# Layer 1 of a two-layer trunk: FFN columns of the context groups placed beside the latents' attention, output projections respread, tanh gates

### What does this kernel compute?

```python
D_MODEL = 1024; GQA_HEADS = 16; GQA_KV_HEADS = 4; WINDOW = 128
FFN_HIDDEN = -(-8 * D_MODEL // (3 * 256)) * 256
...
def trunk_layer(x, cond, layer, common, mix, ctx_kv):
    mod_w, mod_b, norm_g, w_gu, w_down = common
    m = jax.nn.silu(cond) @ mod_w + mod_b
    sh1, sc1, g1, sh2, sc2, g2 = jnp.split(m[:, None, :], N_MOD, axis=-1)
    h = rms_norm(x, norm_g[0]) * (1 + sc1) + sh1
    if layer % 2 == 0:
        mixed, kv = mixer_conv_diff(h, mix, layer, ctx_kv)
    else:
        mixed, kv = mixer_window_gqa(h, mix, ctx_kv)
    x = x + g1 * rms_norm(mixed, norm_g[1])
    h = rms_norm(x, norm_g[2]) * (1 + sc2) + sh2
    gate, up = jnp.split(h @ w_gu, 2, axis=-1)
    f = (jax.nn.silu(gate) * up) @ w_down
    x = x + g2 * rms_norm(f, norm_g[3])
    return x, kv
```

### What was edited?

- The second half of the latents' layer-0 FFN is pulled one unit at every other step, through the attention of both context groups, rather than at every step of the first. Its hidden values go to another part of the buffer `M`.
- The first output projection (`out_a`) and the norm behind it (`na`) are walked beside the second group's attention; the second (`out_b`) runs behind that attention with the latents' norm `ns`.
- Sixteen columns of layer 1's FFN (columns 0 to 7 of groups 0 and 1) are walked beside the latents' projections (four of them) and the latents' attention (twelve); column 8 of group 0 follows at its end. The latents' gates for columns 0 to 10 come together behind their norm.
- Weight pieces are fetched in the order that this needs: columns 0 to 3 three times, 4 to 7 twice, layer 1's output projection once per group.
- In 23 gates, ScalarE computes tanh(x/2) in place of SiLU, and VectorE forms (tanh + 1) times the gate in place, then half of that times the up half. For context groups the first is done in `opened` within the column; for the latents' layer-0 gates it is done ahead of the up half.
- Eight adds of the latents' layer-0 norm move from GpSimd to VectorE.

The diff, cut: the programs of ScalarE and VectorE follow the same order as that of TensorE and are left out here.

```diff
@@ -251,7 +251,7 @@
-            return r1(15424 + i * 512, 512) if i < 2 else M[:, 0, (i + 6) // 2 if i < 10 else 3, :].bitcast(BF16)[:, (i % 2) * 512:(i % 2) * 512 + 512]
+            return r1(15424 + i * 512, 512) if i < 2 else M[:, j // JH, (i + 6) // 2 if i < 10 else 3, :].bitcast(BF16)[:, (i % 2) * 512:(i % 2) * 512 + 512]
...
@@ -319,6 +319,16 @@
+    def gu_pass(l, j, g):
...
+        if l == 0:
+            return (1, True) if g == 2 else (0, g == 1)
+        if j < 4:
+            return g, True
+        if j < 8:
+            return (1, True) if g == 2 else (0, g == 1)
+        return 0, g == 2
...
@@ -360,12 +370,28 @@
-    plan_gu(0, JH, JC, 1)
+    plan_gu(0, JH, 20, 1)
+    plan(("out", 1, 0, 0), 4096, wout_d[1][0])
+    plan_gu(0, 20, 21, 1)
+    plan(("out", 1, 1, 0), 4096, wout_d[1][1])
+    plan_gu(0, 21, JC, 1)
...
-    plan_out(1, 0)
-    plan_qkv(1)
...
-    plan_ffn(1)
+    plan_gu(1, 0, 2, 0)
+    plan(("q", 1, 0, 1), 4096, wq1_d[0])
+    plan_gu(1, 2, 3, 0)
+    plan(("q", 1, 1, 1), 4096, wq1_d[1])
+    plan_gu(1, 3, 4, 0)
+    for i in range(2):
+        plan(("kv", 1, i, 1), 2048, wkv1_d[i])
+    plan_gu(1, 4, 8, 0)
+    plan_gu(1, 0, 4, 1)
+    plan_out(1, 2)
+    plan_gu(1, 8, JH, 0)
+    plan_gu(1, 0, 4, 2)
+    plan_gu(1, 4, 8, 1)
+    plan_dn(1, 0, 0)
+    plan_ffn(1, JH)
...
@@ -376,7 +402,12 @@
-    POOL_ADDS = ("f", 0, 2)
+    OUT_A = (1, 2, 1, 2, 1, 1, 1, 0, 0, 0, 0, 0, 0, 0, 0, 0)
+    OUT_B_NORMS = (4, 1, 1, 1, 1, 1, 1, 2)
+    PS_NORMS = (0, 1, 1, 1, 2, 1, 1, 1, 2, 2, 2, 2, 2, 2)
+    TANH = {(1, j, g) for j in range(8) for g in range(2) if j >= 4 or g == 1} | {(0, j, 2) for j in range(JH, JC)}
+    S1_COLUMNS = {i: jg for i, jg in zip([i for i in range(16) if i % 4 != 3],
+                                         [(j, g) for g in range(2) for j in range(4, 8)] + [(j, 1) for j in range(4)])}
...
@@ -482,20 +513,20 @@
-            wv = piece(("gu", l, j, passes(l, g)[0]), 256)
+            wv = piece(("gu", l, j, gu_pass(l, j, g)[0]), 256)
...
-            p, last = passes(l, g)
+            p, last = gu_pass(l, j, g)
...
-            h_proj(bu[:, 0:W], ("up", l, g, j), wview(tag, 256), 128, ("b", l, g), hT[:, g], 0, W, *([("used", tag)] if g == last else []))
...
-        def gate_up(l, j, g):
-            gate(l, j, g, (0, 1, 2, 3, 4, 5))
-            up(l, j, g, (0, 1, 2, 3, 4, 5))
+            h_proj(bu[:, 0:W], ("up", l, g, j), wview(tag, 256), 128, ("b", l, g), hT[:, g], 0, W, *([("used", tag)] if last else []))
...
+        def gate_up(l, j, g, pool=(0, 1, 2, 3, 4, 5)):
+            gate(l, j, g, pool)
+            up(l, j, g, pool)
...
@@ -505,20 +536,20 @@
-                m = e.matmul(bk[:, 0:W], wv[:, j, :], hid(l, j, g, W), start=j == 0, stop=j == JH - 1)
+                m = e.matmul(bk[:, 0:W], wv[:, j, :], hid(l, half * JH + j, g, W), start=j == 0, stop=j == JH - 1)
...
-                    pool = (0, 1, 2, 3, 4, 5) if half == 0 else (5, 6, 7)
+                    pool = (0, 1, 2, 3, 4, 5) if half == 0 else (5, 6)
...
-                    down(0, half, 2, c, (0, 1, 2, 3, 4, 5) if half == 0 else (5, 6))
+                    down(0, half, 2, c, (0, 1, 2, 3, 4, 5) if half == 0 else (5,))
...
@@ -898,54 +929,59 @@
+            yield
...
-        pa, pb, ps = proj1(0, (0, 1, 2, 3, 4, 5)), proj1(1, (0, 1, 2, 3, 4, 5)), proj1(2, (5, 6, 7))
+        pa, pb, ps = proj1(0, (0, 1, 2, 3, 4, 5)), proj1(1, (0, 1, 2, 3, 4, 5)), proj1(2, (0, 1, 2, 3, 4, 5))
...
-        out_a, out_b, out_s = mixed_out(1, 0, (5,), (7,)), mixed_out(1, 1, (5,), (7,)), mixed_out(1, 2, (0, 1, 2, 3, 4, 5), (7,))
+        out_a, out_b, out_s = mixed_out(1, 0, (5, 6), (7,)), mixed_out(1, 1, (0, 1, 2, 3, 4, 5), (7,)), mixed_out(1, 2, (0, 1, 2, 3, 4, 5), (7,))
+        for i, _ in enumerate(attn1(0)):
+            pull(fs, 1 - i % 2)
+        na = norms(("m", 1, 0), ("b", 1, 0), 0, 512, (6,))
+        for i, _ in enumerate(attn1(1)):
+            if i % 2 == 0:
+                pull(fs, 1)
+            else:
+                pull(out_a, OUT_A[i // 2])
+                pull(na, 2 if i // 2 >= 6 else 0)
+        pull(na, NORM_UNITS)
...
-        for i, _ in enumerate(attn1(0)):
-            pull(fs, 1)
-        na = norms(("m", 1, 0), ("b", 1, 0), 0, 512, (6,))
...
-        for i, _ in enumerate(attn1(1)):
-            if i < 15:
-                pull(ns, 1 if i % 2 else 2)
-                pull(out_a, 1)
-            else:
-                pull(na, 1 if i == 15 else 0)
-                pull(ps, 0 if i % 5 == 4 else 1)
+        for c in range(8):
+            pull(out_b, 1)
+            pull(ns, OUT_B_NORMS[c])
+        pull(out_b, 1)
+        gate_up(1, 0, 0)
+        pull(ns, 5)
+        gate_up(1, 1, 0)
+        pull(ns, NORM_UNITS)
+        for n in range(14):
+            pull(ps, 1)
+            pull(nb, PS_NORMS[n])
+            if n in (3, 7):
+                gate_up(1, 2 + n // 4, 0)
+        pull(ps, 1)
+        pull(nb, NORM_UNITS)
...
-        pull(ps, 14)
...
-            pull(out_b, 1)
-            pull(na, 2)
-            pull(nb, 1 if i >= 11 else 0)
-        pull(na, NORM_UNITS)
...
-        for c in range(8):
+            if i in S1_COLUMNS:
+                gate_up(1, *S1_COLUMNS[i], (5, 6, 7))
+            if i == 16:
+                gate_up(1, 8, 0, (5, 6, 7))
...
+        for c in range(9):
...
-            pull(nb, 1)
-        for j in range(4):
-            gate_up(1, j, 0)
-            pull(out_s, 1)
-            pull(nb, 2)
-        pull(nb, NORM_UNITS)
-        for j in range(4):
-            gate_up(1, j, 1)
-            pull(ns, 3)
-        for g in range(2):
-            gate_up(1, 4, g)
-            pull(ns, 5)
-        pull(ns, NORM_UNITS)
-        for j in range(5):
+        for j, g in ((8, 1), (9, 0), (9, 1), (10, 0)):
+            gate_up(1, j, g)
+            pull(ns, 5 if j < 10 else NORM_UNITS)
+        for j in range(3):
...
-        for j in range(5, JH):
-            for g in range(3):
-                gate_up(1, j, g)
+        gate_up(1, 10, 1)
+        for j in (8, 9, 10, 3, 4, 5, 6, 7):
+            gate_up(1, j, 2)
...
@@ -1087,8 +1123,6 @@
-                if l == 1 and g == 0:
-                    w.wait_ge(*ready(("dn", 0, 1, 2, 7)))
...
@@ -1104,6 +1138,9 @@
+            if (l, j, g) in TANH:
+                e.activation(out=t[:, 0:W], in_=PS[key][:, 0:W], func=AF.Tanh, bias=0.0, scale=0.5).then_inc(*ACT_DONE.mark(key + ("silu",)))
+                return
...
@@ -1438,8 +1480,6 @@
-            if key == POOL_ADDS:
-                return
...
@@ -1608,9 +1648,24 @@
+        def opened(l, j, g):
...
+            x0, W = span(l, g)
+            kg = ("gate", l, g, j)
+            ks = kg + ("silu",)
+            w.wait_ge(*ready(ks))
+            e.scalar_tensor_tensor(TA[ks][:, 0:W], TA[ks][:, 0:W], 1.0, PS[kg][:, 0:W], ALU.add, ALU.mult).then_inc(*DVE_DONE.mark(ks + ("gate",), ("free", kg)))
...
+            if (l, j, g) in TANH:
+                if g < 2:
+                    opened(l, j, g)
+                w.wait_ge(*ready(ku))
+                w.wait_ge(*ready(ks + ("gate",)))
+                e.scalar_tensor_tensor(hid(l, j, g, W), TA[ks][:, 0:W], 0.5, PS[ku][:, 0:W], ALU.mult, ALU.mult).then_inc(*DVE_DONE.mark(("hid", l, g, j), ("free", ku), ("free", ks)))
+                return
...
@@ -1626,10 +1681,12 @@
+                    if half == 1:
+                        opened(0, j, 2)
...
-                        w.wait_ge(*ready(("stored", 1, 0, "v")))
-                        w.wait_ge(*ready(("v", 1, 0, 3, "kept")))
+                        w.wait_ge(*ready(("stored", 1, 1, "v")))
+                        w.wait_ge(*ready(("v", 1, 1, 3, "kept")))
...
@@ -1958,7 +2019,7 @@
-            if tag == ("out", 1, 0, 1):
+            if tag == ("gu", 1, 4, 0):
...
@@ -1968,10 +2029,6 @@
-            if tag == ("q", 1, 0, 1):
-                for c in range(8):
-                    w.wait_ge(*ready((POOL_ADDS, "t", c)))
-                    e.tensor_tensor(xT[:, 2, c, :], xT[:, 2, c, :], TD[(POOL_ADDS, "t", c)], ALU.add).then_inc(*POOL_DONE.mark(("x", POOL_ADDS, c), ("free", (POOL_ADDS, "t", c))))
...
```

More of the change, by code:

```diff
@@ L330, in plan_ffn @@
     def plan_ffn(l, j0=0):
-        for half in range(2):
+        for half in range(j0 // JH, 2):
             for j in range(max(j0, half * JH), half * JH + JH):
@@ L465, in mixed_out @@
             for c in range(8):
-                tag = ("out", l, c // 4, 1 if g > 1 - l else 0)
+                tag = ("out", l, c // 4, g if l == 1 else g // 2)
                 wv = piece(tag, 512)
@@ L471, in mixed_out @@
                     m = e.matmul(bk[:, 0:W], wv[:, k, (c % 4) * 128:(c % 4 + 1) * 128], hT[:, g, k, 0:W], start=k == 0, stop=k == 7)
-                m.then_inc(*PE_DONE.mark(("out", l, g, c), *([("used", tag)] if g in (1 - l, 2) and c % 4 == 3 else [])))
+                m.then_inc(*PE_DONE.mark(("out", l, g, c), *([("used", tag)] if (l == 1 or g) and c % 4 == 3 else [])))
                 if c >= 2:
@@ L879, in out_s1 @@
```

(62 more changed lines are left out.)

17 lines of the change are left out of this document (removed).

### What does the profiler show before the change?

One profiled execution on the slowest core, in us unless ns is written; L12 is line 12 of the kernel. 1 busy time (PEld: TensorE's weight loads), 2 busy tenths in 40 slices (PEclk: granted clock), 3 DMA queues, 4 the chain that ended last, 5 costly groups with the idle time before them and its releaser, 6 DMA issues.

```text
span 1312.9 us, 21436 instructions; the slowest of 8 cores (1306.0 to 1312.9 us)
## 1 busy us (share of the span) xinstructions
PE 1157.9 (88%) x7570; PEld 578.9 (44%) x7570; DVE 532.6 (41%) x1104; ACT 602.6 (46%) x1157; POOL 106.5 (8%) x186
## 2 busy tenths in 40 slices
PE   1679889898888999999999999876879899999995
PEld 0223444343444444444444444434445455555543
DVE  1225676733665252012256013436674421012248
ACT  2345566356566643211256459466676412211132
POOL 1000001000000101000011011040000000000100
PEclk9789999998899999999999999998879999999998
DMA  9857986535555544351487668555303253345233
GB/s 179 168 156 150 192 148 103 91 69 97 97 101 94 97 71 82 64 88 32 69 141 123 112 123 144 97 90 93 57 1 65 37 89 61 65 71 91 44 69 137
DMA packets 37864, 126.66 MB, mean 96 GB/s; under 512 B 7680, under 2 KB 10880, under 8 KB 31360
## 3 DMA queue, kind: packets, MB, share of 16 engines
q0 software_dynamic: 27104, 103.43, 47.0%
q1 hardware_dynamic: 10656, 21.85, 4.9%
HBM read 217.16 MB, written 11.53 MB: 174 GB/s over the span
## 4 chain that ended last, share of the span: by engine, by line
PE 69%; ACT 9%; DVE 9%; issue 6%; DMA 6%; POOL 0%; DVEq 0%; ACTq 0%; SPq 0%; POOLq 0%
PE ps L409 36%; PE ps L508 15%; PE ps L471 5%; PE ps L415 3%; PE ps L404 2%; PE ps L710 2%; DMA s_ring<-modw 2%; DVE s_tdve L1440 2%; DMA s_x<-xp 1%; PE ps L609 1%; ACT L1107 1%; PE ps L424 1%; DVE s_x L1444 1%; ACT s_r L1014 1%; PE ps L729 1%
## 5 line engine op out<-in xcount | busy, mean ns | idle before, releaser
L409 PE MATMUL ps<-s_h,s_ring 128*128 128x512 bf16 (+1 forms) x2736 | 572.9, 368 | 22.1 <-DMA s_ring<-w_in 10.1
L409 PEld LDWEIGHTS ps<-s_h,s_ring 128*128 128x128 bf16 x2736 | 266.6, 99 | 305.2 <-issue 41.9
L1616 DVE TENSOR_TENSOR s_r<-s_tact,ps 128x512 bf16<-128x512 f32 (+1 forms) x114 | 72.5, 636 | 363.8 <-PE ps L409 334.1
L508 PE MATMUL ps<-s_r,s_ring 128*128 128x512 bf16 (+1 forms) x912 | 185.4, 359 | 1.8 <-DVE s_m L1616 1.8
L1107 ACT ACTIVATE s_tact<-ps 128x512 f32<-128x512 f32 (+1 forms) x132 | 73.7, 559 | 227.6 <-PE ps L409 227.3
L996 ACT ACTIVATE s_m<-ps 128x512 f32<-128x512 f32 (+2 forms) x128 | 70.4, 550 | 142.4 <-PE ps L508 74.5
L508 PEld LDWEIGHTS ps<-s_r,s_ring 128*128 128x128 bf16 x912 | 88.5, 98 | 89.7 <-issue 2.6
L974 ACT ACTIVATE s_sqr<-s_m 128x512 bf16<-128x512 f32 (+1 forms) x104 | 60.6, 594 | 71.5 <-DVE s_m L1624 64.5
L471 PE MATMUL ps<-s_h,s_ring 128*128 128x512 bf16 (+1 forms) x384 | 87.5, 375 | 6.1 <-ACT s_m L996 4.1
L404 PE MATMUL ps<-s_sqr,s_ones 128*128 128x512 bf16 (+1 forms) x200 | 68.0, 378 | 19.4 <-ACT s_sqr L974 18.0
L1440 DVE SCALAR_TENSOR_TENSOR s_tdve<-s_m,s_mpar,s_rstd 128x512 f32<-128x512 f32 (+1 forms) x96 | 68.9, 723 | 37.7 <-ACT s_rstd L985 37.7
(11 more groups left out here) (136 smaller groups left out, 1034.4 us busy)
## 6 DMA issues: line engine op xcount, KB each, us to landing
s_ring<-w_gu POOLq DMA_DIRECT2D x66, 512.0 KB, 6.5
s_ring<-modw POOLq DMA_DIRECT2D x24, 1024.0 KB, 10.2
s_ring<-w_down POOLq DMA_DIRECT2D x48, 352.0 KB, 5.5
s_ring<-w_in POOLq DMA_DIRECT2D x10, 1024.0 KB, 10.9
s_ring<-w_out POOLq DMA_DIRECT2D x8, 1024.0 KB, 10.0
s_x<-xp SPq DMA_DIRECT2D x2, 2048.0 KB, 21.9
s_ring<-w_q POOLq DMA_DIRECT2D x4, 1024.0 KB, 11.0
yT<-s_x SPq DMA_DIRECT2D x16, 256.0 KB, 2.0
```

What stands on the lines that cost most here:

```text
L409: m = e.matmul(out, wv[:, k, c0:c0 + 128], h[:, k, s0:s0 + W], start=k == 0, stop=k == 7)
L508: m = e.matmul(bk[:, 0:W], wv[:, j, :], hid(l, j, g, W), start=j == 0, stop=j == JH - 1)
L1616: e.tensor_tensor(hid(l, j, g, W), TA[ks][:, 0:W], PS[ku][:, 0:W], ALU.mult).then_inc(*DVE_DONE.mark(("hid", l, g, j), ("free", ku), ("fre ...
```

### What were the times without the change?

| | |
|---|---|
| median of 3 runs | 1314.68 us (1314.6 to 1314.83) |
| profiled execution | 1314.43 us; span of its slowest core 1312.9 us |
| busy share of the span | TensorE 88%, weight load 44%, VectorE 41%, ScalarE 46%, GpSimd 8% |
| granted TensorE clock, mean of each core | 0.954 to 0.964 |
| chain that ended last | TensorE 69%, ScalarE 9%, VectorE 9%, issue 6%, DMA 6% |

### What did the forecast say?

TensorE was taken as the engine most nearly setting the pace, but not kept fed. Clock loss regained 13 us plus idle time 20 us less 8 us of waits gave 25 us: 1290 us, range 1274 to 1309.

### Faster or slower?

The kernel now needs 2.4% more time.

The changed kernel took 1346.04 us (median of four runs; 1344.88 to 1349.64) against 1314.76 us, a ratio of 1.0238 with an interval of 1.0224 to 1.0251: it is slower by 31 us, where 25 us less had been forecast.

A forecast was written before the change was run, and what follows sets the result against it.

The forecast's parts named there:

- TensorE is unfilled around the attentions: From 840 to 1040 us, TensorE is idle 40.1 of 200 us and loses 16.8 us to the clock; about 57 us fillable.
- the twelve columns: Twelve FFN columns, 41 us, go beside the latents' attention (940 to 990 us, 9.1 us idle, clock 0.80).
- half of the idle time and most of the clock loss would come back: From 840 to 1040 us, filling returns 20 us of idle time and 13 us of clock loss.
- four columns would find room beside the projections: Four FFN columns, 3.4 us each, go beside the projections, 900 to 940 us, where 9.2 us are idle.
- the stretches which the columns leave would shrink by as much: The moved matmuls, 0.213 us each, leave the full stretches, which then shrink.
- more weight fetches fall where the DMA has room: More weight fetches are added where the DMA share is 0.01 to 0.62; they fall under the 8 us charged for waits.
- all new waits come to 8 us: Extra VectorE operations, adds moved from GpSimd and more weight fetches together make waits charged at 8 us.
- tanh columns could stall TensorE through their PSUM banks: Tanh columns hold PSUM banks until VectorE passes; interleaved attention and late norms stall TensorE: about 1322 us, slower given 0.09.
- the late norms: The latents' first norm begins only after that attention; named in the rival of about 1322 us, slower given 0.09.
- nothing for the loads: ScalarE's 25 table loads of 1.28 us (32 us) mostly go, but TensorE is full beside most, so no gain counted.

### Why was the prediction wrong?

The prediction said that 57 us of idle time and lowered clock around layer 1's attentions could be filled by FFN columns, that 33 us of it would come back for 8 us of new waits, and that the kernel would take 1290 us. It took 1346 us, 31 us more than before.

**The main cause: two of the moves cost about 11 and 12 us each, and a third 4 us.** With another place for one weight piece in the ring (the third cost, told below) the kernel took 1341.7 us instead of 1346.0. With, besides, the four columns that had been put beside the latents' projections moved back behind the latents' attention, it took 1329.9 us. With the eight weight pieces not fetched again for the latents' columns instead, it took 1330.5 us; that kernel leaves out the latents' own weights of eight columns and only measures what their fetches cost. With both it took 1317.5 us, against 1314.8 for the kernel before. That accounts for 28 of the 31 us. The rest of the change made the kernel 0.4% slower (interval 0.0 to 0.8%).

- *That TensorE is unfilled around the attentions* was right. In the 200 us from the second attention on, 40 us were idle, and 17 us were lost to a mean granted clock of 0.80 to 0.98. Beside the latents' attention the twelve columns did what was forecast, in sign: that stage came out 3 us shorter than its old length with the moved work added at full rate. It had held about 13 us of idle time and clock loss: it ran from 929 to 979 us on core 1, so that the 17 us read from 940 to 990 us were not its own.
- *That half of the idle time and most of the clock loss would come back* failed. From the first attention to the first down projection, work of equal amount, core 1 was idle for 62.6 us after the change and 43.2 us before, and lost 20.2 us to the clock instead of 18.5. Half of the idle time did come back within the two context groups' attentions, 25.5 us before and 12.7 after. But 21.1 us then stood between them and the latents' attention, where 1.6 had been, and 22.0 us behind the latents' attention, where 10.2 had been. The prediction counted how much idle time there was and how many matmuls would be put there, and not whether the matmuls could run in that idle time.
- *That four columns would find room beside the projections* failed. The 9.2 us of idle time counted for them, at 900 to 940 us, were not those of the projections, which for the most part (89 of 112 matmuls on core 1) ran beside the second group's attention; the change moved them behind it. The idle time there belongs to a norm, a chain through VectorE, ScalarE and TensorE. The column's SiLU stood ahead of the norm's functions in ScalarE's order, waited 2.33 us for its own gate, and brought a table load of 1.28 us for itself and another for the norm. The projections began 8.9 us behind the norm's sums, with 7.1 us of column matmuls in between; without the columns they began 2.5 us behind them. Taking the four columns out (13.6 us of matmuls) shortened the stage by 9 us. An order that changes ScalarE alone was not tried, so how much of this is ScalarE's order and how much the matmuls' own time stays open.
- *That the stretches which the columns leave would shrink by as much* failed, and by the lengths of the stages this is the step that cost most. Behind the latents' attention the sixteen columns had hidden the latents' last norm, and each weight piece had served all three groups. Without them the stage was 15 us longer than its old length less the columns (8 to 18 us by core): 58 us busy of 80 on core 1, at a clock of 0.91. Four columns put back there, 13.6 us of matmuls, made the stage only 1.4 us longer, and TensorE's waits for the squares of that norm fell from 6.6 to 2.6 us.
- *That more weight fetches fall where the DMA has room, and that all new waits come to 8 us* failed: the fetches alone cost 15 us, 11 for the pieces fetched again and 4 for the ring. The DMA was indeed idle beside the latents' attention (share 0.05 before), but five of the eight refetched pieces could not be issued there: the ring was full until the latents had used columns 8 to 10. These five were issued from 1102 to 1107 us, where TensorE was ready for the first at 1105, at 1.9 us of TensorE's work for 512 KB each, and TensorE waited 9.0 us for them on the slowest core. Without the refetch that stage was 72.4 instead of 80.2 us.
- *Nothing in the prediction* stood for the ring's other effect: fourteen more pieces moved the last two columns onto the places of the second down projection's first pieces, so that these could not be fetched ahead. A different place for one piece took 1346.0 us to 1341.7.
- *That tanh columns could stall TensorE through their PSUM banks* was the rival with a time of 1322 us, and the wrong reason for a slower kernel. With SiLU in place of tanh the kernel took 1356.5 us instead of 1341.7, with 51 table loads up to the end of the latents' attention instead of 10, and in the changed kernel no wait of TensorE up to there is put down to the operation that frees a tanh gate's bank. The rival also named the late norms, and these did cost, as told below. The prediction counted nothing for the loads because TensorE was full beside them before; in the new order they would have been paid. The Trainium skill, in "ScalarE: Activation LUTs", section "Table sets: the hidden batching unit", says that exp and tanh lie in one table set, so that changing between them loads nothing. This trace agrees, with 10 loads in place of 51 and none of the 10 at an exp. The Trainium skill, in "ScalarE: Activation LUTs", section "What ACT_TABLE_LOAD costs", gives about 1283 ns for a load, and a drain of about 1380 ns beside it at every switch. The traces show 1283 ns for the load and have no room for the drain: two loads and the activation of 0.60 us between them took 3.2 us together.

The latents' norm now starts late, because their layer-0 FFN was spread over both attentions. The prediction named this and gave it no time of its own. With the FFN put back beside the first attention, and the norm beside the second, the kernel was 7 us slower: the second attention then had TensorE busy for 43.5 of 71 us, and the two attentions took 140 us instead of 118. But the stretch behind them shrank from 80 to 65 us, of which only 2 us are matmuls that had moved. So the late norm, with the columns that cut into it, costs about 13 us, and the spread FFN won more than that. The kernel at 1317.5 us has this cost in it still: up to the latents' attention it took 17 us more than the old length with the moved work, and won 13 in the two stages behind. No run hid the norm there with the FFN spread as it is.

### What carries over to other kernels?

Idle time of the bound engine has an owner: before work is moved into it, see whether the wait is for an engine that the moved work will also use in order, and what the work was hiding where it stands now. When work on shared weights is split in time, count the refetches at the moment at which the ring lets them be issued, not by the mean DMA share, and look where later pieces come to lie. A stage's length, set against its old length plus what was moved, shows where such a change pays; which of its moves is to blame takes a run without that move, since two moves can meet in one stage and cancel in the sum.

### What did the runs show of the hardware?

- Late weights cost more than the wait: behind a 4.1 us wait for a piece, 33 matmuls of 128x512 took 9.79 us at a mean granted clock of 0.75, where the same 33 took 7.29 us in a full stretch at 1.00.
- Cores that do the same work differ by the weights' arrival: with the four columns moved back, the stage behind the latents' attention took 77 to 84 us by core with the refetches and 69.6 to 72.0 without.
- Two function sets in turn on ScalarE can cost far more than a longer formula on VectorE: 41 more table loads of 1.28 us, in place of 23 extra operations of 0.69 us, made the kernel 15 us slower.
